# Norm scales moved from a VectorE multiply into the eviction of transposed x, with a re-ordered start and a re-ordered hand-over between the layers of a two-layer trunk

## The chip, the cores and the metric

One Trainium2 chip; the kernel runs on one of its cores. The metric is the device time of one execution in microseconds (us), the median of several runs. Each core has five engines with a queue of instructions each: PE (TensorE, matrix products; PEld is its weight load), DVE (VectorE), ACT (ScalarE), POOL (GpSimd) and SP (SyncE, which here only issues DMAs). They meet in semaphores.

## The reference

```python
x = x + hybrid_mixer(rmsnorm(x, g_mix), w_in, b_f, mix_gain, w_out, cos, sin)   # two layers
h = rmsnorm(x, ffn_norms[i])
x = x + (swiglu(h, *ffn_params[i]) if i % 2 == 0 else moe_swiglu(h, *ffn_params[i]))
...
return rmsnorm(x, final_norm)

def rmsnorm(x, g):
    y = xf * lax.rsqrt(jnp.mean(xf * xf, axis=-1, keepdims=True) + EPS)
    return (y * g.astype(jnp.float32)).astype(x.dtype)
def swiglu(h, w1, w3, w2):
    return (jax.nn.silu(h @ w1) * (h @ w3)) @ w2
```

x is 256 tokens by 1024 columns in float32. A mixer is one input projection (q, k, v for 16 heads and five forget-gate logits), three kinds of causal attention, a norm, and an output projection. Layer 0 has a dense feed-forward part of width 3584 ("the dense part"), layer 1 a router and eight experts of the same width, two for each token.

## The kernel before

**Products.** Each float32 product is made of three: an operand is cut into a rounded part (`hi`) and the rest (`lo`), and PE runs hi·hi, hi·lo and lo·hi (L1136, L1137, L1138). Weights come by DMA as tiles of 1 MB into six buffers `raw`; ACT copies half a tile into `w_hi` (`cut_hi`, L346), DVE subtracts it for `w_lo` (`cut_lo`, L351). Seven half tiles may be cut ahead. One half tile feeds 12 products in the mixer (`half_product`) and the dense part, which is a stage of s = 0, 1, 2 ...

**Norms.** The left operand of each projection is the transposed, scaled x. A stage number 0 to 5 counts these operands: 0 and 3 are the input projections of layers 0 and 1, 2 the dense part, 5 the router and the experts, 1 and 4 the attention outputs. DVE multiplies x by the norm's gain vector, one weight a column (`gained`, L704, into `h`), PE transposes `h` in pieces of 128 x 128 (`transpose_tokens`, L1122) into four PSUM banks, ACT copies each bank into `hT_hi` (`copy_transposed`, L472) and DVE makes `hT_lo` (L741). The inverse root mean square of each token (`sum_squares`, L698; `root` on ACT; `inverse_root` on DVE) is not in that path: it scales the product's result later. The gain vectors come by DMA from POOL, one at a time.

**Order of the work.** Every engine's program is written out by hand, in one fixed order, and so are the loads on SP, which wait only for free buffers. The work is: loads and the first norm; the mixer of layer 0 (24 half tiles of input projection with the attention steps between them, among them `forget`, 32 products with 10 columns after s = 1, L1171; then the output projection); the dense part of 42 tiles in 7 groups (w1, w3, then later w2 of a group; `silu`, `hidden`, `transpose_hid`, `hid_hi`, `hid_lo` carry a group's values from one to the other); the mixer of layer 1; the router; eight experts in a loop; the final norm. The results of w2 gather in banks 4 to 7 and are added to x at the end of the dense part (L965), those of the output projection are added to x by half (L921).

Of the kernel before, what the change touches and what calls it, by code (L numbers as in the profile page):

```python
# [37 lines left out]
P = 128  # L38
# [37 lines left out]
C_ID, C_LT, C_ONE, C_IOTA = 0, 128, 256, 384  # L76
# [60 lines left out]
def hybrid_trunk(nc, a, out):  # L137
    ctx = ExitStack()
    with ctx:
# [36 lines left out]
        before = const[:, C_LT:C_LT + P]  # L176
        ones = const[:, C_ONE:C_ONE + P]
# [30 lines left out]
        y_lo = in_work("y_lo", o, [P, D])  # L208

# [39 lines left out]
        const_in, x_in, small_in = sem("const_in"), sem("x_in"), sem("small_in")  # L249
# [4 lines left out]
        h_ready = sem("h_ready")  # L254
# [36 lines left out]
        def linker(eng, s):  # L291
# [3 lines left out]
            def link(ins):  # L295
# [14 lines left out]
        hid_before_cut = {2 * (up_tile(g + 1) + 1 if g + 1 < NG else down_tile(g)) + CUT_SLOTS: g for g in range(NG)}  # L310
        expert_hid_before_cut = {2 * (up_tile(g + 1) + 1 if g + 1 < NG else down_tile(g) - 1) + CUT_SLOTS: g
                                 for g in range(NG)}
# [5 lines left out]
        def turned(stage, b):  # L318


            return bank[(4, 5, 2, 3)[b] if stage % 3 == 0 else 4 + b]
# [18 lines left out]
        def cut_hi(act, m, trip=0):  # L340

            n = m // 2
            act.wait_ge(tile_in[n % RAW_SLOTS], 16 * transfers(n) + per_trip(trip, 16 * (PER_FFN // RAW_SLOTS)))
# [42 lines left out]
        def _(sp):  # L386
# [10 lines left out]
            sp.dma_start(wr[:, :, :], a["router"]).then_inc(small_in, 16)  # L397
            for layer in range(2):
                for i in range(MIX_TILES):
                    load(MIX0[layer] + i, a[f"l{layer}_mix"][i])  # L400
# [43 lines left out]
        def _(pool):  # L444
            order = ("l0_norm_mix", "l0_mix_gain", "l0_norm_ffn", "l1_norm_mix", "l1_mix_gain", "l1_norm_ffn",
                     "final_norm")

            freed = ((h_ready, 4), (y_ready, 2), (h_ready, 8), (h_ready, 12), (y_ready, 4), (h_ready, 16))
            link = linker(pool, pool_chain)
            for i, name in enumerate(order):  # L450
# [3 lines left out]
                if i in (1, 4):  # L454

                    if i == 1:
                        pool.wait_ge(const_in, 16)
                    for beta, (kind, b) in enumerate(BLOCKS):
                        if kind == "qk" and b:
                            pool.wait_ge(proj_by_dve, 6 * (i // 3) + beta + 1)  # L460
                            rotate(pool, link, b, 1, rope_by_pool)
# [3 lines left out]
        def _(act):  # L465
            link = linker(act, act_chain)

            def copy_transposed(stage, banks=range(4)):

                for b in banks:  # L470
                    act.wait_ge(tr_done, 4 * stage + b + 1)
                    act.copy(hT_hi[:, 2 * b:2 * b + 2, :], turned(stage, b)[:, :].rearrange("p (k t) -> p k t", k=2)  # L472
                             ).then_inc(hT_hi_done, 1)
# [12 lines left out]
            def mixer(layer):  # L486
                n0 = MIX0[layer]
                if not layer:

                    root(0, rstd_x)  # L490
                act.wait_ge(wf_in, 32 * (layer + 1))
                act.copy(wf_cut[:, :, 0, :], wf[:, :, :]).then_inc(wf_hi_done, 1)
                if not layer:
                    for m in halves(0):
                        cut_hi(act, m)
                copy_transposed(3 * layer)
                if not layer:
                    for m in halves(1):
                        cut_hi(act, m)
                    act.wait_ge(small_in, 16)  # L500
                    act.copy(wr_cut[:, :, 0, :], wr[:, :, :]).then_inc(wr_hi_done, 1)
                else:
                    root(3, rstd_x)
                for s in range(4, CUT_SLOTS):
# [65 lines left out]
            def hid_hi(count, trip, tokens):  # L570

                for t in range(tokens):
                    act.wait_ge(hid_tr_done, count + t + 1 + per_trip(trip, NG))
                    cols = CH * (P if tokens == TT else CAP)
                    of = t if tokens == TT else count % 2
                    act.copy(hidT_hi[:, of, 0:cols], turned_hid(t, tokens)[:, 0:cols]).then_inc(hidT_hi_done, 1)
# [8 lines left out]
            for m in range(4, 2 * PER_FFN + 4):  # L585

                if m in hid_before_cut:
                    hid_hi(TT * hid_before_cut[m], 0, TT)
# [10 lines left out]
            act.wait_ge(rstd_ready, 6)  # L599
            for t in range(TT):  # L600
# [14 lines left out]
            def expert(pass_no, e, last):  # L615

                trip = moe_trip(pass_no, e)
                for m in range(CUT_SLOTS, 2 * PER_FFN + CUT_SLOTS):
                    if m in expert_hid_before_cut:
                        hid_hi(TT * NG + expert_hid_before_cut[m], trip, 1)  # L620
# [908 lines left out]
```

## Time and profile before

| | |
|---|---|
| time, median of 3 runs | 1619.97 us (1618.86 to 1621.32) |
| profiled execution: its own time | 1620.46 us |
| profiled execution: span of the core | 1618.7 us |
| PE busy | 1546.3 us, 96% of the span |
| DVE busy | 1256.6 us, 78% |
| ACT busy | 1020.5 us, 63% |
| the eight experts | from 605.7 to 1603 us |

A line of the profile names the line of the kernel that issued an instruction, its engine and operation, then what it writes and reads; a helper's line gathers all its callers. "Idle before" is time in which the engine stood still just before, and what ended it. PEclk is the TensorE clock that was granted as a share of full speed: 1.00 is 2.4 GHz, 0.50 is 1.2 GHz. The time lies 1.8 us above the span.

### The profile page before, as it was taken

How to read it: one execution, taken by the hardware profiler on the slowest of the kernel's cores; microseconds unless marked ns; L12 is line 12 of the kernel's file. 1: busy time of each engine (PE TensorE's matmuls, PEld its weight loads, DVE VectorE, ACT ScalarE, POOL GpSimd, SP SyncE). 2: the span in 40 equal slices, each digit the busy share in tenths (PEclk: the TensorE clock that was granted, in tenths of full speed). 3: DMA queues.
4: the chain of work that ended last, by engine and by line, in shares of the span. 5: the costliest groups of instructions: out<-in, count | busy, mean ns of one | idle time of the engine just before them, and what ended most of it. 6: DMA issues, size and time to landing. Idle time of an engine off the chain costs nothing.

```text
span 1618.7 us, 21282 instructions
## 1 busy us (share of the span) xinstructions
PE 1546.3 (96%) x7128; PEld 1200.1 (74%) x7128; DVE 1256.6 (78%) x1557; ACT 1020.5 (63%) x1237; POOL 18.7 (1%) x47
## 2 busy tenths in 40 slices
PE   5997999999899779999999999999999999999996
PEld 4776788888677657777777777777777777777774
DVE  5665754454566579989989989989989989988996
ACT  4453444444245337777777777777777777777774
POOL 0010000000001000000000000000000000000000
PEclk9997999999799779999999999999999999999998
DMA  9331555555332238989999989988988999998991
GB/s 368 110 127 65 193 185 182 182 182 182 117 130 105 70 113 314 369 333 348 361 351 348 369 334 350 372 333 342 379 336 340 378 351 336 361 359 344 358 367 74
DMA packets 61547, 437.69 MB, mean 270 GB/s; under 512 B 7220, under 2 KB 7220, under 8 KB 8884
## 3 DMA queue, kind: packets, MB, share of 16 engines
q1 hardware_dynamic: 60484, 433.31, 71.4%
q0 software_dynamic: 1008, 3.67, 0.6%
q8 instruction: 31, 0.51, 0.1%
q14 instruction: 24, 0.20, 0.0%
HBM read 435.91 MB, written 1.05 MB: 270 GB/s over the span
## 4 chain that ended last, share of the span: by engine, by line
PE 89%; DVE 7%; issue 2%; ACT 1%; DMA 1%; DVEq 0%; SPq 0%; ACTq 0%
PE bank L1136 27%; PE bank L1138 26%; PE bank L1137 26%; PE bank L1373 2%; DVE w_lo L351 2%; PE bank L1299 1%; PE bank L1384 1%; DVE hid L817 1%; ACT w_hi L346 1%; PE bank L1220 1%; PE bank L1233 1%; PE bank L1219 1%; DMA const<-in_const 1%; PE bank L1251 1%; PE bank L1250 0%
## 5 line engine op out<-in xcount | busy, mean ns | idle before, releaser
L351 DVE TENSOR_TENSOR w_lo<-raw,w_hi 128x1024 fp32r<-128x1024 f32 x820 | 986.7, 1223 | 226.1 <-ACT w_hi L346 211.7
L346 ACT CAST w_hi<-raw 128x1024 fp32r<-128x1024 f32 x820 | 854.7, 1051 | 417.8 <-PE bank L1138 417.5
L1136 PE MATMUL bank<-w_hi,hT_hi 128*112 128x512 f32 (+1 forms) x1376 | 553.8, 403 | 6.2 <-DVE hT_lo L741 2.9
L1138 PE MATMUL bank<-w_hi,hT_lo 128*112 128x512 f32 (+1 forms) x1376 | 544.7, 396 | 0.0
L1137 PE MATMUL bank<-w_lo,hT_hi 128*112 128x512 f32 (+1 forms) x1376 | 543.9, 395 | 0.0
L1136 PEld LDWEIGHTS bank<-w_hi,hT_hi 128*112 128x112 f32 (+1 forms) x1376 | 248.5, 181 | 79.8 <-issue 4.9
L1138 PEld LDWEIGHTS bank<-w_hi,hT_lo 128*112 128x112 f32 (+1 forms) x1376 | 248.0, 180 | 72.5
L1137 PEld LDWEIGHTS bank<-w_lo,hT_hi 128*112 128x112 f32 (+1 forms) x1376 | 248.6, 181 | 67.7
L1136 PE MATMUL bank<-w_hi,hidT_hi 128*112 128x512 f32 (+1 forms) x560 | 222.6, 398 | 4.2 <-DVE hidT_lo L948 4.2
L1138 PE MATMUL bank<-w_hi,hidT_lo 128*112 128x512 f32 (+1 forms) x560 | 221.4, 395 | 0.0
L1137 PE MATMUL bank<-w_lo,hidT_hi 128*112 128x512 f32 (+1 forms) x560 | 221.0, 395 | 0.0
L1136 PEld LDWEIGHTS bank<-w_hi,hidT_hi 128*112 128x112 f32 (+1 forms) x560 | 99.4, 178 | 37.1 <-DVE w_lo L351 4.5
L1138 PEld LDWEIGHTS bank<-w_hi,hidT_lo 128*112 128x112 f32 (+1 forms) x560 | 99.5, 178 | 30.7
L1137 PEld LDWEIGHTS bank<-w_lo,hidT_hi 128*112 128x112 f32 (+1 forms) x560 | 99.4, 178 | 29.8
L1122 PE MATMUL bank<-const,h_tok 128*128 128x128 f32 x96 | 18.5, 363 | 33.9 <-DVE h_tok L704 21.9
L568 ACT ACTIVATE hid<-bank 112x512 f32<-112x512 f32 x56 | 33.5, 599 | 18.2 <-PE bank L1138 18.2
L948 DVE TENSOR_TENSOR hidT_lo<-bank,hidT_hi 128x448 fp32r<-128x448 f32 (+1 forms) x70 | 43.6, 631 | 0.0
L472 ACT CAST hT_hi<-bank 128x512 fp32r<-128x512 f32 x24 | 12.5, 597 | 48.0 <-PE bank L1122 48.0
L1122 PEld LDWEIGHTS bank<-const,h_tok 128*128 128x128 f32 x96 | 15.6, 190 | 36.2 <-issue 15.4
L1299 PEld LDWEIGHTS bank<-const,hid 112*128 112x128 f32 (+1 forms) x280 | 33.1, 140 | 8.9
L520 ACT ACTIVATE hid<-hid,small 128x128 f32<-128x128 f32 x64 | 28.6, 448 | 15.0 <-DVE small L821 14.8
L939 DVE TENSOR_TENSOR hid<-hid,bank 112x512 f32<-112x512 f32 x56 | 38.1, 680 | 0.0
(179 smaller groups left out, 740.9 us busy)
## 6 DMA issues: line engine op xcount, KB each, us to landing
raw<-in_l_experts SPq DMA_DIRECT2D x336, 1024.0 KB, 4.8
raw<-in_l_ffn SPq DMA_DIRECT2D x42, 1024.0 KB, 4.9
raw<-in_l_mix SPq DMA_DIRECT2D x32, 1024.0 KB, 4.9
const<-in_const SPq DMA_DIRECT2D x1, 1168.5 KB, 9.1
x_res<-in_x SPq DMA_DIRECT2D x1, 1024.0 KB, 4.9
gain<-in_l_norm_mix POOLq DMA_DIRECT2D x2, 512.0 KB, 6.5
gain<-in_l_mix_gain POOLq DMA_DIRECT2D x2, 512.0 KB, 6.0
gain<-in_l_norm_ffn POOLq DMA_DIRECT2D x2, 512.0 KB, 3.8
```

The lines of the kernel that those rows point to most:

```text
L346: act.copy(w_hi[:, m % CUT_SLOTS, :], raw_half(m)).then_inc(hi_done, 1)
L351: dve.tensor_tensor(w_lo[:, m % CUT_SLOTS, :], raw_half(m), w_hi[:, m % CUT_SLOTS, :].bitcast(F32), ALU.subtract).then_inc(cut_done, 1)
L520: ins = act.activation(row, row, ACT.Exp, bias=negmax[:, hh, t:t + 1], accum_out=rowsum[:, t, hh:hh + 1])
L568: act.activation(hid[0:rows, t, :], bank[t][0:rows, :], ACT.Silu, scale=scale).then_inc(silu_done, 1)
L939: dve.tensor_tensor(hid[0:CAP, t, :], hid[0:CAP, t, :], bank[2 + t][0:CAP, :], ALU.mult).then_inc(hid_done, 1)
L948: dve.tensor_tensor(hidT_lo[:, of, 0:cols], turned_hid(t, tokens)[:, 0:cols], hidT_hi[:, of, 0:cols].bitcast(F32), ALU.subtract).then_inc( ...
L1122: ins = pe.transpose(turned(stage, k // 2)[:, c0:c0 + P], h[:, t, k * P:(k + 1) * P], ident)
L1136: pe.matmul(out, a_hi, hi, start=first, stop=False)
L1137: pe.matmul(out, a_hi, lo, start=False, stop=False)
L1138: return pe.matmul(out, a_lo, hi, start=False, stop=last)
L1299: ins = pe.transpose(turned_hid(t, tokens)[:, c * width:(c + 1) * width], hid[0:width, t, c * P:(c + 1) * P], ident[0:width, 0:width])
L1373: ins = pe.matmul(bank[4 + half][:, k * CAP:(k + 1) * CAP], h[:, t, kk * P:(kk + 1) * P], rows, start=(t == 0), stop=(t == TT - 1))
```

## The change

For stages 0, 2, 3 and 5 PE transposes x itself. The gains lie in `const` as columns (one per partition, `gain_of`), and the multiply is done in the two evictions: ACT writes `hT_hi` with `scale=gain`, DVE makes `hT_lo` with one scalar_tensor_tensor, each as two instructions of 256 columns for a bank in place of one of 512. Transposes go bank by bank and in two halves (`transpose_x`), the second half of stages 0 and 3 behind the first half tile of products. `h` is still made by DVE for stage 5 alone, where the experts gather from it, behind the copies (`gained`).

The first loads are re-ordered: the identity and the gains (90 KB of `const`), half of x, half of weight tile 0, the rest of both, then tiles 1 and 2, the rest of `const`, tiles 3 to 5, and the router's weights. The sum of squares of stages 0 and 3 comes behind the copies. In the dense part odd groups keep their turned values in a second buffer (`hidT2`, laid over the mixer's work area); the last group is turned one tile earlier; and the last w2 tile is worked bank by bank, each bank followed by its addition to x (`add_down`), with the first transposes of stage 3 ahead of the last bank. POOL loads four gain vectors in place of seven. In the program of the experts' loop no instruction is added, taken or moved.

```diff
+        def gain_of(stage, k):
+            return const[:, C_GAIN + stage * KD + k:C_GAIN + stage * KD + k + 1]
...
+        def turned_values(g, t, tokens):
+            if tokens == TT:
+                return (hidT2_hi[:, t, :], hidT2_lo[:, t, :]) if g % 2 else (hidT_hi[:, t, :], hidT_lo[:, t, :])
...
-            return bank[(4, 5, 2, 3)[b] if stage % 3 == 0 else 4 + b]
+            return bank[(4, 6, 2, 3)[b] if stage % 3 == 0 else 4 + b]
...
-            sp.dma_start(x[:, :, :], a["x"].rearrange("b (t p) d -> p (b t) d", p=P)).then_inc(x_in, 16)
-            sp.dma_start(const[:, :], a["const"]).then_inc(const_in, 16)
+            sp.dma_start(const[:, 0:C_FIRST], a["const"][:, 0:C_FIRST]).then_inc(first_in, 16)
+            sp.dma_start(x[:, :, 0:WIDE], x_rows[:, :, 0:WIDE]).then_inc(x_in, 16)
+            sp.dma_start(raw[:, 0, 0:HALF_TILE], a["l0_mix"][0][:, 0:HALF_TILE]).then_inc(half_in, 16)
+            sp.dma_start(x[:, :, WIDE:D], x_rows[:, :, WIDE:D]).then_inc(x_rest_in, 16)
+            sp.dma_start(raw[:, 0, HALF_TILE:TILE], a["l0_mix"][0][:, HALF_TILE:TILE]).then_inc(tile_in[0], 16)
...
+                    for k in range(2):
+                        ins = act.activation(hT_hi[:, 2 * b + k, :], turned(stage, b)[:, k * S:(k + 1) * S], ACT.Copy,
+                                             scale=gain_of(stage, 2 * b + k))
+                    ins.then_inc(hT_hi_done, 1)
...
+            add_down(0, 0)
+            add_down(0, 1)
+            add_down(1, 0)
+            copy_transposed(3, (0, 1))
+            add_down(1, 1)
+            dve.wait_ge(x_ready, 8)
+            mixer(1)
+            sum_squares(0, link)
+            copy_transposed(5, (2, 3))
             for t in range(TT):
-                for half in range(2):
-                    xs = x[:, t, half * 512:(half + 1) * 512]
-                    link(dve.tensor_tensor(xs, xs, bank[4 + 2 * t + half][:, :], ALU.add))
-                    gained(3, t, half)
-            norm_products(3, range(4))
-            mixer(1)
-            norm_products(5, (2, 3), behind=[2 * FFN0[1] + m for m in (4, 5)])
+                gained(t)
+            sum_squares(1, link)
+            variance(5, TT)
...
+            def transpose_x(stage, half, ready, value):
+                pe.wait_ge(ready, value)
+                for b in (2 * half, 2 * half + 1):
+                    for t in range(TT):
+                        for k in (2 * b, 2 * b + 1):
+                            ins = turn_chunk(stage, x, t, k)
+                    ins.then_inc(tr_done, 1)
...
+                    if s == 0:
+                        transpose_x(3 * layer, 1, *((x_ready, 8) if layer else (x_rest_in, 16)))
...
+                    if kind == "w2" and tokens == TT and j == PER_FFN - 1:
+                        for out in range(2):
+                            for t in range(TT):
+                                hi, lo = turned_values(g, t, TT)
+                                for c, m in enumerate(halves(n)):
...
+                                if out == 1 and t == 0:
+                                    transpose_x(3, 0, x_ready, 6)
...
-                    if j == down_tile(NG - 2) + (1 if tokens == TT else 0):
+                    if j == down_tile(NG - 2):
                         transpose_hid(NG - 1)
```

On DVE, at the very start of the program, stood the two sums of squares, then the multiplies by the gain, and only then the first weights (`w_lo`).

```order
L698 ISA hid,small<-x_res 128x1024
L698 ISA small 128x1
L698 ISA hid,small<-x_res 128x1024
L698 ISA small 128x1
L685 TENSOR_SCALAR small<-small 128x2
L749 TENSOR_TENSOR w_forget_cut<-w_forget,w_forget_cut 128x8x5
L704 TENSOR_TENSOR h_tok<-x_res,gain 128x512 x4
L351 TENSOR_TENSOR w_lo<-raw,w_hi 128x1024 x2
```

On the same engine at the same place now (L780 makes `hT_lo`, L372 is `cut_lo`, L737 a sum of squares):

```order
L780 SCALAR_TENSOR_TENSOR hT_lo<-bank,const,hT_hi 128x256 x2
L372 TENSOR_TENSOR w_lo<-raw,w_hi 128x1024
L780 SCALAR_TENSOR_TENSOR hT_lo<-bank,const,hT_hi 128x256 x2
L372 TENSOR_TENSOR w_lo<-raw,w_hi 128x1024
L780 SCALAR_TENSOR_TENSOR hT_lo<-bank,const,hT_hi 128x256 x2
L372 TENSOR_TENSOR w_lo<-raw,w_hi 128x1024
L780 SCALAR_TENSOR_TENSOR hT_lo<-bank,const,hT_hi 128x256 x2
L794 TENSOR_TENSOR w_forget_cut<-w_forget,w_forget_cut 128x8x5
L737 ISA hid,small<-x_res 128x1024
```

The multiplies are gone, the copies of the four banks stand first with a half tile's `w_lo` between each, and the sums of squares moved behind the cut of the forget weights.

On PE, at the end of the dense part, all transposes of stage 3 followed the last product of the last w2 tile (before):

```order
L1136 MATMUL bank7<-w_hi,hidT_hi 128x512
L1137 MATMUL bank7<-w_lo,hidT_hi 128x512
L1138 MATMUL bank7<-w_hi,hidT_lo 128x512
L1122 MATMUL bank4<-const,h_tok 128x128 [waits h_ready]
L1122 MATMUL bank4<-const,h_tok 128x128
L1122 MATMUL bank5<-const,h_tok 128x128 x2
L1122 MATMUL bank2<-const,h_tok 128x128 x2
L1122 MATMUL bank3<-const,h_tok 128x128 x2
```

On PE at that place now (bank 7 is the last bank of the dense result, bank 0 the first product of layer 1):

```order
L1218 MATMUL bank5<-w_hi,hidT_lo 128x512
L1186 MATMUL bank4<-const,x_res 128x128 [waits x_ready]
L1186 MATMUL bank4<-const,x_res 128x128 x3
L1186 MATMUL bank6<-const,x_res 128x128 x4
L1216 MATMUL bank7<-w_hi,hidT_hi 128x512
L1217 MATMUL bank7<-w_lo,hidT_hi 128x512
L1218 MATMUL bank7<-w_hi,hidT_lo 128x512
...
L1216 MATMUL bank0<-w_hi,hT_hi 128x512 [waits cut_done,hT_done]
```

The first eight transposes moved ahead of the six products of bank 7; the other eight come after the first 12 products of layer 1.

On DVE, between the mixer of layer 1 and the router (L973 copies the router's logits), before:

```order
L921 TENSOR_TENSOR x_res<-x_res,bank 128x512
L704 TENSOR_TENSOR h_tok<-x_res,gain 128x512
L698 ISA hid,small<-x_res 128x1024
L698 ISA small 128x1
L741 TENSOR_TENSOR hT_lo<-bank,hT_hi 128x512 x2
L698 ISA hid,small<-x_res 128x1024
L698 ISA small 128x1
L685 TENSOR_SCALAR small<-small 128x2
L351 TENSOR_TENSOR w_lo<-raw,w_hi 128x1024 x2
```

On DVE at that place now (L973 is now the addition to x, L742 the multiply that makes `h`):

```order
L973 TENSOR_TENSOR x_res<-x_res,bank 128x512 x2
L737 ISA hid,small<-x_res 128x1024
L737 ISA small 128x1
L780 SCALAR_TENSOR_TENSOR hT_lo<-bank,const,hT_hi 128x256 x4
L742 TENSOR_TENSOR h_tok<-x_res,gain 128x1024 x2
L737 ISA hid,small<-x_res 128x1024
L737 ISA small 128x1
L724 TENSOR_SCALAR small<-small 128x2
L372 TENSOR_TENSOR w_lo<-raw,w_hi 128x1024 x2
```

The multiplies left the place ahead of the copies, and all of `h`, 2 x 1024 columns, is made between the copies and the second sum of squares.

## Rows read from the trace of the kernel before

**Rows 1.** The page, part 1: busy us, share of the span, instructions of each engine.

```profile
PE 1546.3 (96%) x7128; PEld 1200.1 (74%) x7128; DVE 1256.6 (78%) x1557; ACT 1020.5 (63%) x1237; POOL 18.7 (1%) x47
```

**Rows 2.** By windows, the experts: length, PE, PEld, DVE, ACT, POOL, PEclk, DMA, GB/s.

```profile
605.70:1603.00 997.30, 995.84 (x4560) 760.05 (x4560) 896.28 (x863) 756.38 (x805) 0.00 (x0) 1.00 0.91 344
```

**Rows 3.** The chain that ended last, 0 to 40 us: start, length, what.

```profile
1.27 9.09 DMA const<-in_const
10.51 1.23 DVE hid L698
20.16 0.50 PE bank L1136
26.02 3.55 PE bank L1171 x32
36.78 0.69 ACT work L539
```

**Rows 4.** By windows, as rows 2: the start.

```profile
0.00:4.40 4.40, 0.00 (x0) 0.00 (x0) 0.00 (x0) 1.28 (x1) 0.87 (x5) 1.00 0.50 176
4.40:10.00 5.60, 0.00 (x0) 0.00 (x0) 0.00 (x0) 0.00 (x0) 0.00 (x0) 1.00 0.92 360
20.10:25.60 5.50, 5.44 (x23) 4.43 (x24) 5.50 (x9) 5.50 (x7) 0.00 (x0) 1.00 1.00 416
29.40:32.70 3.30, 3.30 (x9) 2.63 (x10) 1.64 (x4) 0.00 (x0) 0.00 (x0) 0.50 1.03 425
```

**Rows 5.** Groups of instructions, shapes apart: busy us, mean ns, idle before.

```profile
L346 ACT CAST w_hi<-raw 128x1024 fp32r<-128x1024 f32 x820 | 854.7, 1051 | 417.8 <-PE bank L1138 417.5 <-issue 0.2
L351 DVE TENSOR_TENSOR w_lo<-raw,w_hi 128x1024 fp32r<-128x1024 f32 x820 | 986.7, 1223 | 226.1 <-ACT w_hi L346 211.7 <-DVE work L843 0.2
L520 ACT ACTIVATE hid<-hid,small 128x256 f32<-128x256 f32 x32 | 15.8, 495 | 0.0
L472 ACT CAST hT_hi<-bank 128x512 fp32r<-128x512 f32 x24 | 12.5, 597 | 48.0 <-PE bank L1122 48.0
L800 DVE SCALAR_TENSOR_TENSOR h_tok<-bank,small,const 128x256 f32<-128x256 f32 x10 | 4.8, 484 | 0.4
```

**Rows 6.** PE in order of time, 177 to 186 us, into the dense part.

```profile
179.80 0.49 PE L1136 MATMUL bank<-w_hi,hT_hi 128*128 128x512 f32 x1 [1.25 <-DVE hT_lo L741]
185.91 0.50 PE L1136 MATMUL bank<-w_hi,hT_hi 128*128 128x512 f32 x1 [0.24 <-DVE w_lo L351]
```

**Rows 7.** DVE and PE in order of time, end of the dense part.

```profile
393.08 1.41 DVE L936 SCALAR_TENSOR_TENSOR hid<-bank,small,hid 128x512 f32<-128x512 f32 x2 [0.44 <-PE bank L1138]
404.08 1.03 PE L1299 MATMUL bank<-const,hid 128*128 128x128 f32 x8
407.89 0.59 PE L1136 MATMUL bank<-w_hi,hidT_hi 128*128 128x512 f32 x1 [2.78 <-DVE hidT_lo L948]
420.94 0.69 DVE L965 TENSOR_TENSOR x_res<-x_res,bank 128x512 f32<-128x512 f32 x1 [6.04 <-PE bank L1138]
```

**Rows 8.** PE in order of time, the first products of layer 1 and of its `forget`.

```profile
428.54 0.80 PE L1136 MATMUL bank<-w_hi,hT_hi 128*128 128x512 f32 x1 [0.19 <-DVE hT_lo L741]
435.82 0.17 PE L1171 MATMUL bank<-w_forget_cut,hT_hi 128*128 128x10 f32 x1
```

**Rows 9.** By windows, as rows 2: stretches at half clock.

```profile
407.90:411.60 3.70, 3.70 (x9) 2.96 (x10) 0.00 (x0) 0.00 (x0) 0.00 (x0) 0.54 0.03 13
439.80:445.80 6.00, 6.00 (x16) 4.71 (x16) 1.64 (x4) 0.52 (x1) 0.00 (x0) 0.51 0.43 161
131.70:148.40 16.70, 10.63 (x50) 9.91 (x49) 10.19 (x31) 2.03 (x6) 0.60 (x1) 0.50 0.03 10
```

**Rows 10.** The chain that ended last, from the mixer of layer 1 to the router.

```profile
582.51 0.70 DVE x_res L921
587.76 1.13 DVE hid L698
592.07 0.42 DVE work L973
```

More of the change, by code:

```diff
@@ L488, in mixer @@
                 if not layer:
-                    root(0, rstd_x)
+                    act.wait_ge(first_in, 16)
+                copy_transposed(3 * layer, (0, 1))
+                if not layer:
+                    for m in halves(0):
+                        cut_hi(act, m)
+                copy_transposed(3 * layer, (2,))
+                if not layer:
+                    cut_hi(act, 2)
+                copy_transposed(3 * layer, (3,))
                 act.wait_ge(wf_in, 32 * (layer + 1))
@@ L493, in mixer @@
                 if not layer:
[L494 to L499, printed above, removed]
+                    cut_hi(act, 3)
+                cut_hi(act, 2 * n0 + 4)
+                root(3 * layer, rstd_x)
+                if layer:
                     act.wait_ge(small_in, 16)
                     act.copy(wr_cut[:, :, 0, :], wr[:, :, :]).then_inc(wr_hi_done, 1)
-                else:
-                    root(3, rstd_x)
-                for s in range(4, CUT_SLOTS):
+                for s in range(5, CUT_SLOTS):
                     cut_hi(act, 2 * n0 + s)
@@ L740, in copy_transposed @@
                     dve.wait_ge(hT_hi_done, 4 * stage + b + 1)
+                    if stage % 3 != 1:
+                        for k in range(2):
+                            ins = dve.scalar_tensor_tensor(
+                                out=hT_lo[:, 2 * b + k, :], in0=turned(stage, b)[:, k * S:(k + 1) * S],
+                                scalar=gain_of(stage, 2 * b + k), in1=hT_hi[:, 2 * b + k, :].bitcast(F32),
+                                op0=ALU.mult, op1=ALU.subtract)
+                        ins.then_inc(hT_done, 1)
+                        continue
                     dve.tensor_tensor(hT_lo[:, 2 * b:2 * b + 2, :], turned(stage, b)[:, :].rearrange("p (k t) -> p k t", k=2),
@@ L772, in mixer @@
                                       ).then_inc(wr_cut_done, 1)
-                for s in range(4, CUT_SLOTS):
+                for s in range(5, CUT_SLOTS):
                     cut_lo(dve, 2 * n0 + s)
@@ L787, in cumulate @@
                     dve.wait_ge(forget_ln, layer + 1)
+                    if not layer:
+                        dve.wait_ge(const_in, 16)
                     link(dve.tensor_scalar(fox[:, 0, :], fox[:, 0, :], 0.0, None, ALU.min))
@@ L920, in mixer @@
                         xs = x[:, t, half * 512:(half + 1) * 512]
[L921 to L922 removed]
+                        dve.tensor_tensor(xs, xs, bank[2 * half + t][:, :], ALU.add).then_inc(x_ready, 1)
                     if half == 0:
@@ L1161, in mixer @@
                 n0 = MIX0[layer]
-                transpose_tokens(3 * layer, h_ready, 8 * layer, 2)
+                if not layer:
+                    transpose_x(0, 0, x_in, 16)
                 def forget():
```

198 lines of the change are left out of this document (122 added, 76 removed).

## The prediction

> **What bounds the kernel now.** I read the page first: PE is busy 96% of the span [rows 1], and by windows 995.84 of the experts' 997.30 us at full clock [rows 2]. The change leaves that stretch's program as it is, so it can act only in the first 606 us, where PE waits or runs at the lower of its two clock levels (1.2 in place of 2.4 GHz). There I followed the chain that ended last, and PE in order of time where it stands still. At the start the chain waits for the load of `const`, which lands at 1.27 + 9.09 = 10.36 us, then runs through DVE's sums and multiplies; the first product stands at 20.16 us [rows 3]. At the entrance of the dense part PE stops for 1.25 and 0.24 us [rows 6], near its end for 2.78 us; at the hand-over to layer 1 the last product's result is added from 420.94 us on [rows 7], and the next product starts at 428.54 [rows 8]. At the router DVE alone is the chain from 582.51 to 592.07 us [rows 10].
>
> PE's prices: 23 products in 5.44 us at PEclk 1.00 [rows 4] are 0.233 us each (they overlap): 12 of a half tile 2.8 us, 24 of a tile 5.6. At 0.50, 9 take 3.30 us [rows 4] and 16 take 6.00 [rows 9]; I take 0.42, so 0.19 more a product. Eight transposes take 1.03 us with their tail [rows 7], 0.9 until the next product can start.
>
> **The eviction pair.** ACT now empties a bank with two instructions of 256 columns and a per-partition scale. The nearest row is an activation of 256 columns with a per-partition operand, 0.495 us; the one copy before took 0.597 [rows 5]. The pair is 0.99 us end to end, some 0.87 if the second starts a little before the first ends, as products and casts in a row do. DVE's pair is 2 x 0.484 = 0.97 at most [rows 5], 0.87 with overlap. I take 0.87 for both. The old `hT_lo` was one instruction of about 0.7, so a bank's way from PE to ready costs about 0.4 us more where PE waits for it; banks that turn ready while PE multiplies hide that.
>
> **Start.** The bytes ahead of the first transposes fall from const and x (2.2 MB) to 0.09 + 0.52 = 0.61 MB. By 4.4 us 176 GB/s x 4.4 = 0.77 MB had come [rows 4], a part of it POOL's gain vector, so I put half of x at 4.5 us. At 0.36 to 0.42 MB per us [rows 4] half of tile 0 lands at 5.9, the rest of x at 7.2, the other half tile at 8.8, tile 1 at 11.3, tile 2 at 13.8, the rest of const at 16.4. Then, by engine: transposes 4.5 to 5.4; ACT evicts banks 0 and 1 from 5.0 to 6.7 and cuts (1.05 [rows 5]) until 7.7; DVE has `hT_lo` at 6.8 and `w_lo` (1.22 [rows 5]) at 9.0. First product at 9.0, not 20.16. s = 0 until 11.8, eight transposes until 12.7, s = 1 until 15.5. DVE meanwhile works down bank 1, half tile 1 (11.2), bank 2 (14.1), half tile 2 (15.4), bank 3 (16.2), the forget weights (16.4). So `forget` starts at 16.45, after 1 us of idle PE, and ends about 3.7 us later at 20.15 (29.57 before [rows 3]). Behind it the clock stood at 0.50 for nine products [rows 4], 9 x 0.19 = 1.65 us lost; I leave that as it is. s = 2 and 3 are done at 20.15 + 5.6 + 1.65 = 27.4; before, ACT took their result at 36.78 [rows 3]. **-9.4 us.** The sums of squares (1.23 each [rows 3]) now stand behind the forget weights; with two cuts they carry the token scales to about 22.3 us and the scaling of the forget logits to 26.5, ahead of 27.4. Their new wait for the rest of x (7.2) is long over. Const's late rest (16.4) is first used after 27 us, by DVE and later by POOL's rotations; without that cover both would wait one for one. Bounds: the bytes allow 4.0 for half of x; tiles half a tile late and DVE a pair or two behind cost 2 us: -7.5 to -10.4.
>
> **Splitting the loads.** The rows show the queue full at 416 to 425 GB/s with several transfers in line [rows 4]. The Trainium skill (DMA: Bandwidth & Descriptors, Bandwidth) asks for transfers of at least 1 MiB and gives 78% of peak for 1 MB, less for smaller ones. By the page, four half loads at 0.34 MB per us (an estimate from its 78% of 435 GB/s) would land 1.2 us later, and the start would give -8.2.
>
> **Into the dense part.** PE waits for the first bank of the second half. It is complete after 4 transposes, not 6 (-0.2), and costs 0.4 more; the second sum of squares, the table load and the next cut stand behind the pairs, so the stall of 0.24 us grows likewise. **+0.4** (0 to 0.8). The transposes of the first half have two half tiles or more of products as cover; the multiplies removed there were hidden too.
>
> **The last group of the dense part.** Its values are ready on DVE at 394.5 and are turned at 404.08; PE then waits 2.78 us [rows 7] and runs nine products at 0.54 of the clock [rows 9], 1.65 us lost. Turned one tile (5.6 us) earlier, the copies lie under a tile of products. **-4.4** (-2.8 if the clock falls there anyway).
>
> **Hand-over.** From the start T of the last tile: banks 4 and 6 are done at T + 2.8 and added to x by T + 3.6, bank 5 is done at 4.2, eight transposes at 5.1, bank 7 at 6.5. Meanwhile bank 4 gets its `hT_hi` (5.6) and `hT_lo` (6.45): the first product of layer 1 starts at T + 6.5, with no margin but no wait. Behind that DVE has bank 6, the last addition (8.0), two sums (10.5), banks 2 and 3 (12.4) and the forget weights; PE's new wait for the last addition comes at 9.3, s = 1 behind it at 10.2, `forget` at 13.0. Before, T = 407.89 + 1.65 + 5.6 = 415.14 and `forget` at 435.82 [rows 8], 20.7 us; now 13.0. **-7.7**, of which 435.82 - 428.54 - 5.6 = 1.7 is half clock. Bounds: pairs at full price and a late addition let PE wait up to 0.8, and the clock may still fall: -5.2 to -7.7. The half clock behind this `forget` cost 16 x 0.19 = 3.0 us [rows 9]; I leave it, between 0 and that.
>
> **Router.** DVE is the chain [rows 10], so each of its instructions counts. The additions end at 582.51 + 1.3 = 583.8, the first sum at 585.2, the four copies (which wait for ACT's pairs) at 587.0; `h`, two multiplies of 1024 columns in place of two of 512, ends at 589.3 (priced as `w_lo`'s 1.22 [rows 5], less overlap), the second sum at 590.6, and variance, two cuts and root take 3.2 as before (588.9 to 592.07): 593.8 against 592.07. **+1.8** (+0.8 to +2.5). PE's router products come 1 us earlier and gain nothing, since their result waits for DVE.
>
> **Sum.** -9.4 + 0.4 - 4.4 - 7.7 + 1.8 = -19.3 on the profiled execution's 1620.46 gives 1601.2 us. That execution lies 0.5 above the median of the runs; I forecast 1601.0.
>
> **Rivals.** *The first products run at half clock.* Some 4 us without work lie between the first transposes and the first product. Against it: after 20 us with hardly any work on PE the rows show 1.00 from 20.10 us on [rows 4]. For it: near 408 and at 131.7 us the clock fell in or after a lull [rows 9]. Twelve products cost 2.3 us more and eight transposes 0.9, less the 1 us that PE waits for `forget` anyway: 1603.2. The Trainium skill (TensorE: Matmul & The Clock Gate, Part 1) calls the lower clock the default, which work releases; by that rule this rival comes true, though before 20.16 us the trace does not follow it. Chance 0.17.
>
> *The wait of the last group or of the hand-over comes back*, because a semaphore is met later than its instructions suggest, as with DVE's copies behind the third addition. Against it: DVE stood idle for 6.04 us ahead of 420.94 [rows 7]. It would give back 4 to 6 us: 1606. Chance 0.08.
>
> *Slower.* The clock could stay at 0.50 through the input projection of layer 0, since the gaps before s = 1 and `forget` come early. Each us at 0.50 loses 0.45, so 43 us of it eat the gain; all 24 half tiles would lose 24 x 12 x 0.19 = 55: 1656. Against it: under dense products half clock ended after 3.3 to 6.0 us [rows 4, 9]; the long stretch of 16.7 us held only 10.63 us of PE work, in small pieces [rows 9]. Chance 0.02.
>
> *It does nothing*, within 0.2%: the loads would have to end the start's wait as late as before, and DVE the hand-over's. 0.02. My forecast: 0.71.
>
> **How the numbers follow.** The likeliest case gives 1601.0. All bounds at their best (-10.4, 0, -4.4, -7.7, +0.8, and -1.5 for half of the clock behind the second `forget`) make -23.2: 1597. At their worst, -7.5 + 0.8 - 2.8 - 5.2 + 2.5 = -12.2: 1608. The range 1596.5 to 1608 takes in the first rival and half of the second. A difference of 0.2% (3.2 us) is about what can be told from none here. Faster 0.96, within it 0.02, slower 0.02.
>
> **What the new profile would show.** First product near 9 us; s = 3 done near 27; no wait ahead of the last two w2 tiles; 13 to 14 us from the last w2 tile to `forget`; the copy of the router's logits 11.3 us after the last two additions begin, not 9.6; experts 997 us long. I am wrong if half of x lands later than 6 us, if DVE is more than 2 us behind at `forget`, or if the clock falls in places where it did not.

## The result, and the profile after

The changed kernel takes 1611.95 us in the median of 5 runs (1609.07 to 1612.69), the kernel before 1619.97 (1618.86 to 1621.32); the ratio is 0.9942, 95% interval 0.9931 to 0.9953. It is faster, by 8.0 us between the medians and 9.4 by the ratio, where 19 were forecast, and 1611.95 lies outside the range. The profiled execution took 1610.52 us with a span of 1608.7 (1620.46 and 1618.7 before), so the two traces differ by 10.0 us. The page's first row answers to [rows 1]; PE's busy time hardly moved, 1546.3 before:

```profile
PE 1546.9 (96%) x7128; PEld 1197.2 (74%) x7128; DVE 1251.6 (78%) x1559; ACT 1024.6 (64%) x1253; POOL 17.1 (1%) x44
```

The chain of the start (start, length, what; compare [rows 3]). The chain no longer runs through the constants' load, but through the first half of weight tile 0:

```profile
1.68 7.42 DMA raw<-in_l_mix
...
11.58 0.77 PE bank L1216
12.34 0.43 PE bank L1217
...
20.51 3.74 PE bank L1252 x32
...
31.53 0.70 ACT work L576
```

The half tile lands at 9.10 us, the first product starts at 11.58, the products step by 0.43 until 14.7, and ACT takes the result of s = 3 at 31.53: 5.25 us earlier than 36.78, not 9.4. By windows (as [rows 4]; length, PE, PEld, DVE, ACT, POOL, PEclk, DMA, GB/s):

```profile
5.00:7.00 2.00, 1.94 (x8) 1.57 (x8) 0.00 (x0) 0.75 (x2) 0.00 (x0) 1.00 0.96 254
9.00:11.00 2.00, 0.00 (x0) 0.00 (x0) 0.80 (x1) 1.04 (x1) 0.00 (x0) 1.00 1.08 426
11.58:14.70 3.12, 3.12 (x7) 2.45 (x8) 1.86 (x3) 1.04 (x1) 0.00 (x0) 1.00 1.01 423
```

Between 5 and 7 us, with the first half tile and GpSimd's gain vector under way, the DMA engines are busy 0.96 and move 254 GB/s; I had counted on 360 to 420. Between 9 and 11 us, with the second halves of x and of tile 0 under way, they move 426. The last row warns of the clock's column: it says 1.00, yet seven products begin in 3.12 us, the step of the half clock. The trace's first record of the clock stands at 14.73 us, so ahead of that the 1.00 is not a measurement.

Into the dense part, PE in order of time (in brackets its idle time; compare [rows 6]): 1.47 and 0.41 us for 1.25 and 0.24, so +0.39.

```profile
175.52 0.50 PE L1216 MATMUL bank<-w_hi,hT_hi 128*128 128x512 f32 x1 [1.47 <-DVE hT_lo L780]
181.81 0.50 PE L1216 MATMUL bank<-w_hi,hT_hi 128*128 128x512 f32 x1 [0.41 <-DVE w_lo L372]
```

The chain at the end of the dense part and into layer 1 (compare [rows 7, 8]). The last group is turned at 395.34, products run on to 411.68, x is turned, layer 1 multiplies at 413.96 and `forget` starts at 420.72; no long wait is left:

```profile
395.34 0.87 PE bank L1382 x8
...
413.96 0.50 PE bank L1216
...
420.72 3.47 PE bank L1252 x32
```

And at the router (compare [rows 10]). The copy of the logits follows the additions by 11.2 us, 9.6 before; the gather then takes 6.93, 5.74 before:

```profile
567.24 1.30 DVE x_res L973 x2
...
578.45 0.42 DVE work L1041
...
585.05 6.93 PE bank L1473 x32
...
593.33 0.48 PE bank L1216
```

At the additions the new trace is 15.3 us ahead, at the first expert product 12.4 (593.33; 605.75 before), at the end 10.0. Part of the gain is thus lost in the experts, in which the change leaves every instruction as it was. Equal marks of the program show it: the turn of a group of the dense part (every six tiles) and the scatter behind an expert. Before, then after:

```profile
202.97 0.87 PE bank L1299 x8
...
375.37 0.87 PE bank L1299 x8
...
617.14 1.39 PE bank L1384 x6
...
1493.07 1.40 PE bank L1384 x6
```

```profile
198.95 0.87 PE bank L1382 x8
...
371.98 0.87 PE bank L1382 x8
...
604.77 1.38 PE bank L1484 x6
...
1482.85 1.39 PE bank L1484 x6
```

Five turns take 173.03 us, 34.61 each; before 172.40, 34.48 each. Seven experts take 878.08, 125.44 each; before 875.93, 125.13 each. The rate is lower throughout.

### The profile page after: what moved, and what is told of

It reads as the page before. It is cut to its first block, busy times and chain, and to the rows that moved or that the text cites. A ratio compares the mean times of both kernels' runs of the same rounds, so it can differ in the third digit from the quotient of the medians.

```text
span 1608.7 us, 21294 instructions
## 1 busy us (share of the span) xinstructions
PE 1546.9 (96%) x7128; PEld 1197.2 (74%) x7128; DVE 1251.6 (78%) x1559; ACT 1024.6 (64%) x1253; POOL 17.1 (1%) x44
## 4 chain that ended last, share of the span: by engine, by line
PE 90%; DVE 6%; issue 2%; ACT 1%; DMA 0%; DVEq 0%; SPq 0%; ACTq 0%
PE bank L1216 27%; PE bank L1217 27%; PE bank L1218 27%; PE bank L1473 2%; DVE w_lo L372 2%; PE bank L1382 2%; PE bank L1484 1%; DVE hid L869 1%; ACT w_hi L367 1%; PE bank L1186 1%; PE bank L1301 1%; PE bank L1314 1%; PE bank L1300 1%; PE bank L1332 1%; PE bank L1331 0%
## 5 line engine op out<-in xcount | busy, mean ns | idle before, releaser
L372 DVE TENSOR_TENSOR w_lo<-raw,w_hi 128x1024 fp32r<-128x1024 f32 x820 | 986.7, 1223 | 222.5 <-ACT w_hi L367 213.2
L1216 PE MATMUL bank<-w_hi,hT_hi 128*112 128x512 f32 (+1 forms) x1376 | 555.7, 404 | 10.2 <-DVE w_lo L372 5.0
L1382 PE MATMUL bank<-const,hid 112*128 112x112 f32 (+1 forms) x280 | 37.9, 261 | 0.0
L557 ACT ACTIVATE hid<-hid,small 128x128 f32<-128x128 f32 x64 | 28.6, 448 | 13.5 <-DVE small L873 13.3
L613 ACT CAST hidT_hi<-bank 128x448 fp32r<-128x448 f32 (+1 forms) x70 | 36.8, 536 | 0.7 <-PE bank L1382 0.7
L505 ACT ACTIVATE hT_hi<-bank,const 128x256 fp32r<-128x256 f32 x32 | 12.7, 475 | 38.1 <-PE bank L1186 38.1
```

The source lines that it names most:

```text
L372: dve.tensor_tensor(w_lo[:, m % CUT_SLOTS, :], raw_half(m), w_hi[:, m % CUT_SLOTS, :].bitcast(F32), ALU.subtract).then_inc(cut_done, 1)
L557: ins = act.activation(row, row, ACT.Exp, bias=negmax[:, hh, t:t + 1], accum_out=rowsum[:, t, hh:hh + 1])
L613: act.copy(turned_values(g, t, tokens)[0][:, 0:cols], turned_hid(t, tokens)[:, 0:cols]).then_inc(hidT_hi_done, 1)
L1216: pe.matmul(out, a_hi, hi, start=first, stop=False)
L1382: ins = pe.transpose(turned_hid(t, tokens)[:, c * width:(c + 1) * width], hid[0:width, t, c * P:(c + 1) * P], ident[0:width, 0:width])
```

## The experiments

Two questions were open. Are the products slower because their operands lie at other addresses, or because of the new program? And is the start late because of GpSimd's transfer, the small loads, or the clock? All times are medians; "before" is the kernel before on the same chip. The groups of runs were on different chips, so where two changed kernels are compared across chips, the ratios count as much as the times.

| kernel | us, lowest to highest (runs) | before | ratio, 95% interval |
|---|---|---|---|
| before again | 1621.48 (1) | 1621.54 | |
| after again | 1610.70, 1608.44 to 1612.08 (4) | 1621.54 | 0.9930, 0.9913 to 0.9947 |
| gain late | 1610.05, 1607.48 to 1610.68 (4) | 1621.54 | 0.9927, 0.9911 to 0.9944 |
| loads whole | 1613.06, 1612.88 to 1613.43 (4) | 1621.54 | 0.9950, 0.9933 to 0.9967 |
| old addresses | 1606.58, 1605.44 to 1608.10 (4) | 1620.36 | 0.9918, 0.9902 to 0.9935 |
| before, padded 192 bytes | 1624.45, 1623.39 to 1625.44 (9) | 1620.36 | 1.0027, 1.0016 to 1.0037 |
| before, padded 128 bytes | 1628.87 (1) | 1621.77 | |
| before, padded 256 bytes | 1621.57 (1) | 1621.77 | |
| late turn | 1615.99, 1614.04 to 1617.58 (9) | 1620.36 | 0.9973, 0.9963 to 0.9983 |
| hand-over undone | 1614.22, 1613.98 to 1616.65 (5) | 1620.99 | 0.9958, 0.9944 to 0.9972 |
| router order | 1609.53, 1607.80 to 1609.85 (4) | 1620.36 | 0.9932, 0.9915 to 0.9948 |
| combined | 1604.57, 1602.19 to 1605.69 (4) | 1621.77 | 0.9905, 0.9888 to 0.9921 |
| combined, busy | 1603.56, 1603.25 to 1604.96 (4) | 1621.77 | 0.9899, 0.9882 to 0.9915 |
| busy, fitted | 1601.78, 1600.17 to 1602.67 (4) | 1620.99 | 0.9879, 0.9862 to 0.9895 |
| forget spread | 1602.77, 1600.29 to 1604.18 (4) | 1620.99 | 0.9890, 0.9874 to 0.9907 |

**Both kernels once more.**

> The kernel before, unchanged, for a second profile. If the rate of the products belongs to the kernel, the six-tile turn of the dense part takes 34.49 us again; if it differs from one execution or one chip to the next, it comes out near 34.6 here as it did in the changed kernel's profile, and the span shifts by 0.3% with it.

> The changed kernel, unchanged, for a second profile beside the kernel before on the same chip. If the rate belongs to the kernel: six-tile turn 34.61 us again, expert turn 125.4, about 8.0 us gained on the kernel before. If it belongs to the execution: 34.49 and 125.0, and about 2.4 us more gained in that profile. In both, first product near 11.6 and result of the first stage's turn near 31.5.

In new executions five dense turns take 172.38 us before (204.73 to 377.11) and 173.03 after; seven experts 875.27 and 877.97. The rate belongs to the kernel. The chain of the kernel before shows something else:

```profile
20.07 0.80 PE bank L1136
20.86 0.43 PE bank L1137
```

Its first products also run at the half clock here. In the one trace from which I predicted they did not [rows 3, 4].

**Addresses or program?** The 48 new columns of `const` push every tensor allocated behind it 192 bytes further in its partition.

```diff
-const = sb("const", [P, C_END])
+const = sb("const", [P, C_END - 6 * KD])      # norm scales no longer in it
 ...
 counts = sb("counts", [1, 16], I32)
+gains = sb("gains", [P, 6 * KD])               # behind all others
```

> The changed kernel, but the 48 columns of norm scales stand in a tensor of their own behind all others, so that every other tensor keeps the address it had in the kernel before; the scales come by a small transfer that ScalarE issues. Theory A, the products' step depends on where their operands lie in SBUF: the six-tile turn of the dense part takes 34.49 us again and an expert 125.05, and the time falls by about 4 us below the changed kernel's 1610.7. Theory B, the step comes from the changed program itself: 34.61 and 125.42 stay, and the time is within 1 us of 1610.7.

```diff
 (kernel before)
-const = sb("const", [P, C_END])
+const = sb("const", [P, C_END + 48])           # 48 columns that nothing uses
```

> The kernel before with 48 unused columns behind its constants and nothing else changed. Theory A (addresses): the six-tile turn takes 34.61 us instead of 34.49, an expert 125.42 instead of 125.05, and the time rises by about 4 us. Theory B (program): 34.49 and 125.05, time the same within 1 us.

The first and last marks in the chains of the kernel with the old addresses (dense turns, then experts):

```profile
200.72 0.87 PE bank L1384 x8
...
373.11 0.87 PE bank L1384 x8
...
603.75 1.40 PE bank L1486 x6
...
1479.02 1.40 PE bank L1486 x6
```

and of the experts in the padded kernel before:

```profile
618.70 1.38 PE bank L1384 x6
...
1496.84 1.39 PE bank L1384 x6
```

Old addresses bring back 34.48 and 125.04 us. The time is 4.1 us below 1610.70, but on another chip; by the ratios it is 2 us below the changed kernel's second group of runs and 4 below its first. Padding alone, in the old program and on one chip, makes 125.45 and 34.61 and adds 4.1 us. Theory A is shown from both sides. The price follows from the marks: 8 experts x 0.40 + 7 dense turns x 0.13, about 4 us. Two other paddings (32 and 64 columns in the same line) ask which shifts are harmless:

> The kernel before with 32 unused columns behind its constants: all tensors behind them lie 128 bytes further in each partition. The changed kernel moved them by 192 bytes and slowed the products' step from 233.3 to 234.3 ns. If the shift has to be a multiple of 128 bytes: the six-tile turn stays at 34.49 us and an expert at 125.05. If it has to be a larger multiple, or if any shift slows: 34.6 and 125.4.

> The kernel before with 64 unused columns behind its constants, a shift of 256 bytes. If a multiple of 128 or of 256 bytes keeps the step: 34.49 us and 125.05. If any shift slows it: 34.6 and 125.4.

Padded by 128 bytes, dense turns and experts:

```profile
204.74 0.87 PE bank L1299 x8
...
377.07 0.87 PE bank L1299 x8
...
618.72 1.38 PE bank L1384 x6
...
1500.88 1.38 PE bank L1384 x6
```

Padded by 256 bytes, the experts:

```profile
618.77 1.40 PE bank L1384 x6
...
1494.08 1.40 PE bank L1384 x6
```

128 bytes leave the dense turn at 34.47 but make an expert 126.02 us, a full microsecond more; 256 bytes change nothing (125.04, and 34.48 a dense turn). Neither of my two readings of the first (all kept, or all slowed as by 192) came true. Dense and expert products differ in their stationary width (128 and 112 columns); which operand's address it is was not tried.

**The start: GpSimd's transfer or small loads?**

```diff
 # GpSimd, ahead of its first transfer
+pool.wait_ge(tile_in[0], 16)
```

> The changed kernel, but GpSimd starts its first transfer (the 0.5 MB gain vector of the mixer) only when the first weight tile is in. Theory A, the gain vector takes a share of the transfer rate from the first loads: half of tile 0 lands about 1.2 us earlier (near 7.9) and the other half of x with it, the first product comes near 10.4, the time falls by about 1 us. Theory B, the small rows of the split loads move slowly whatever is beside them: landings stay at 9.1 and 11.8, first product 11.6, the time is the same within 0.5 us.

```diff
 # SyncE
-sp.dma_start(x[:, :, 0:WIDE], ...)
-sp.dma_start(raw[:, 0, 0:HALF_TILE], ...)
-sp.dma_start(x[:, :, WIDE:D], ...)
-sp.dma_start(raw[:, 0, HALF_TILE:TILE], ...)
+sp.dma_start(x[:, :, :], ...)
+sp.dma_start(raw[:, 0, :], ...)
```

> The changed kernel with the two splits undone: x in one transfer, weight tile 0 in one transfer behind it, the rest as changed. Theory A (the gain vector's share): the bytes count, so x lands near 7.5 and all of tile 0 near 11.8, the first product comes at about 14 and the time rises by about 2.4 us. Theory B (small rows are slow): x lands near 6.5 and the whole tile near 9.5, the first product comes near 11.8, and the time is the same or up to 1 us less.

The chain with the late gain vector, and its half tiles in the list of DMA issues (KB each, median us from issue to landing; 8.2 in the unchanged kernel's second profile):

```profile
1.21 3.75 DMA x_res<-in_x
...
6.28 1.63 ACT hT_hi L507 x4
7.91 0.94 ACT w_hi L367
...
10.25 0.77 PE bank L1218
```

```profile
raw<-in_l_mix SPq DMA_DIRECT2D x2, 512.0 KB, 6.4
```

The first half tile now lands at 7.2 us, 1.9 earlier, before ACT is free at 7.91, and the first product starts 1.26 us earlier than in the unchanged kernel's second profile (11.51). So theory A's 1.2 came true for the product; the time fell by 0.65, inside the runs' scatter. What holds the product now is no load of weights: ACT starts its pairs at 6.28, where I had 5.0, because half of x landed at 4.96 (4.5) and the first four transposes took 1.10 us, the eight 1.94 for 1.03 in [rows 7]. The transfer rate of this kernel, and then that of the kernel with whole loads:

```profile
5.00:7.00 2.00, 1.91 (x8) 1.56 (x8) 0.00 (x0) 0.72 (x2) 0.00 (x0) 1.00 0.76 241
7.00:9.00 2.00, 0.03 (x1) 0.00 (x0) 1.00 (x3) 1.84 (x4) 0.00 (x0) 1.00 1.05 419
```

```profile
5.00:7.00 2.00, 0.27 (x2) 0.30 (x3) 0.00 (x0) 0.00 (x0) 0.00 (x0) 1.00 0.97 389
```

Between 5 and 7 us whole loads move 389 GB/s. The split loads move 254, and 241 when GpSimd's transfer is held back, so the first half tile is slow by itself. Small rows as such, theory B, are not the reason: the other halves of x and of tile 0 have the same rows, and with them under way the engines move 419 GB/s here (7 to 9 us) and 426 in the changed kernel (9 to 11 us). Why the first half tile is slow stays open. Whole tile 0 lands at 10.31 and the first product comes at 12.78, between the two forecasts, and the kernel is 2.4 us slower. Splitting loses transfer rate there and still pays, since the first products need only half.

The Trainium skill says that the DMA engines alternate between the queues packet by packet (DMA: Bandwidth & Descriptors, Queues, rings and completion order). The 8.2 us beside GpSimd's transfer, and 6.4 without it, agree with that. The Trainium skill also says that transfers should be 1 MiB or more (same page, Bandwidth). 389 against 241 GB/s agrees with it; 419 and 426 with half loads under way do not.

**The last group and the hand-over, each undone alone.**

```diff
 # late turn: dense part only
-if j == down_tile(NG - 2):
+if j == down_tile(NG - 2) + 1:
     transpose_hid(NG - 1)
```

> The changed kernel with one part undone: the last group of the dense part is turned one tile later again, as before. By the prediction's steps the wait ahead of the last two tiles comes back and costs 4.4 us (with the half clock that followed it up to 6): first w2 product of the last group late, layer 1 starts 4.4 to 6 us later, time near 1615 to 1617. Rival: the tile-by-tile buffers alone hide it, and the time stays within 1 us of the changed kernel's.

```profile
405.46 1.21 DVE hidT_lo L1002 x2
406.71 0.50 PE bank L1217
...
425.85 3.47 PE bank L1253 x32
```

The wait is back on the chain: DVE's copies, then the last group at 406.71. From its turn at 374.07 to `forget` it takes 51.78 us where the changed kernel takes 48.74 (371.98 to 420.72): 3.0 us, without a half clock. The median is 4.0 above the changed kernel's first, 5.3 above its second (5 and 7 by the ratios). 3 are placed by the trace, which is of the fastest of the nine runs; where the rest lies is open.

```diff
 # hand-over undone
-if kind == "w2" and tokens == TT and j == PER_FFN - 1:
 ...
-elif kind == "w2":
+if kind == "w2":
 ...
-dve.wait_ge(down_done, 2 * half + t + 1)
+dve.wait_ge(half_used, 2 * (FFN0[0] + PER_FFN))
 ...
+transpose_x(3, 0, x_ready, 6)
 mixer(1)
```

> The changed kernel with one part undone: the last dense tile is worked as the others, all four sums into x wait for its end, and x is turned for layer 1 behind the first two of them. Theory of the prediction: TensorE then waits for two sums (1.30), the turn (0.45 of it new), an eviction pair (0.84) and VectorE's pair (0.88), some 3.2 to 4 us between the last dense product and the first of layer 1, with up to 1.5 us of half clock behind it: time 1614 to 1616.5 where the changed kernel has 1610.7 to 1612. Rival: the sums and evictions were never on TensorE's path, and the time stays within 1 us.

```profile
414.55 1.29 DVE x_res L1017 x2
...
418.39 0.64 PE bank L1213
419.03 0.43 PE bank L1214
```

Two sums, turn, pair and pair stand on the chain as listed, 3.84 us until the first product, and the steps behind it are 0.43. The trace is of the slowest of its five runs. In it `forget` stands at 426.68, 53.27 us after the turn at 373.41, where the changed kernel takes 48.74: 4.5 us. The time is 1614.22, inside 1614 to 1616.5. Before, 7.6 us lay between the first sum and the first product of layer 1 (420.94 and 428.54 [rows 7, 8]). The other 3.8 belong to what this variant does not bring back: by the chain of the kernel before, the multiplies and two of the four sums. No run undoes these alone.

**The router.** VectorE's order, in place of scales first and cuts ahead of the root:

```diff
-for t in range(TT):
-    gained(t)
 sum_squares(1, link)
 variance(5, TT)
-for m in (4, 5):
-    cut_lo(dve, 2 * FFN0[1] + m)
+for t in range(TT):
+    gained(t)
 inverse_root(5, rstd_x, link)
 ...
+cut_lo(dve, 2 * FFN0[1] + 4)
 dve.wait_ge(mask_ready, 1)
 dve.wait_ge(pos_done, 1)
 ...
+cut_lo(dve, 2 * FFN0[1] + 5)
 cut_lo(dve, 2 * FFN0[1] + 6)
```

> The changed kernel with VectorE's work ahead of the router's logits reordered: the second sum of squares and the variance first, then the two products with the scale while ScalarE takes the root, and the two weight cuts (1.18 us each) behind the logits, one of them in the wait for the positions. If the router's +1.65 us are VectorE's queue, as read, the logits' copy starts about 2.2 us earlier (578.0 where the changed kernel's profile has 580.2) and the time falls by about 2.2 us. Rival: the late cuts hold up a tile's load or the first expert's products, and the gain is given back by the fifth half tile.

```profile
569.14 1.29 DVE x_res L973 x2
...
578.08 0.42 DVE work L1039
...
592.53 0.48 PE bank L1216
```

From additions to copy 8.94 us, from additions to the first expert product 23.4; 11.21 and 26.1 in the changed kernel. The queue is what it was read to be: 2.3 us come out of it, and 2.2 are left at the end, since the changed kernel's second profile, which reaches the additions at about the same time (569.00), took 1612.08 us and this one 1609.85. The medians alone do not show the gain: 1.2 us below the changed kernel's second group of runs and 2.4 below its first, but by the ratios 0.9932 against 0.9930 and 0.9942.

**Put together, and the clock of the start.**

> The changed kernel with the three findings put together: old addresses, GpSimd's first transfer behind the first weight tile, VectorE's router order. If they add: 1606.6 of the old addresses, less 1.0 for the start (first product 1.3 us earlier), less 2.2 for the router: about 1603.4. Rival: they overlap at the clock (a stretch that ends sooner falls back to the half clock later), and it stays at 1605 to 1606.

1604.57 lies between the sum, 1603.4, and the rival's 1605 to 1606, and the runs cover both: that the three add up fully is not shown. The next two kernels add repeated transposes of a part of x into a bank that nobody reads:

```diff
+def keep_busy(count):
+    for i in range(count):
+        pe.transpose(bank[7][:, (i % 4) * P:(i % 4 + 1) * P], x[:, 0, 0:P], ident)
 ...
 transpose_x(0, 0, x_in, 16)
+keep_busy(28)            # fitted: 16; and 24 (10) behind the second turn (s = 1)
```

> As the combined kernel, and TensorE repeats a transpose of x into an unused bank 28 times ahead of the first products and 24 times behind the second turn of x, where it otherwise waits. If the half clock of the first products and of the forget products comes from the idle engine ahead of them: the first twelve steps 0.23 apart instead of 0.43 (2.4 us less for those that are at the half clock now), the 32 forget products in 3.5 us instead of 4.8 to 5.4, and the time falls by 2.5 to 4 us. If the clock rises a set time after the load begins whatever is done before: the steps stay at 0.43 at first, and the time is the same within 0.7 us.

> As the combined kernel with repeated transposes, but 16 of them ahead of the first products (3.4 us at the half clock, which fit into the wait for the weights) and 10 behind the second half tile's products, ahead of the forget products. Theory A (the half clock of the start comes from the idle engine, and the first try merely had too many): first product near 10.1, full step from about 10.8, forget products from about 18.2 in 3.5 us, and result of the first stage about 2.8 us earlier than the first try's 31.7: time near 1601. Theory B (the start is bounded by loads and evictions): the result comes no earlier than 31 and the time stays at 1603 to 1604.5.

The first try's products step at 0.23 from the start, but its 28 transposes last to 11.9 us and hold up the first product (10.10 in the combined kernel): 1.0 us gained. Fitted:

```profile
10.09 0.47 PE bank L1220
10.56 0.23 PE bank L1221
...
28.67 0.70 ACT work L580
```

None of the three kernels that keep PE busy has a step of 0.43 in its first products; the nine other profiles of the changed kernel and its variants have 6 to 11 of them: theory A, the idle engine. The result is taken 4.1 us earlier than in the combined kernel (32.77), of which 2.8 us are left in the median: 1601.78, the fastest kernel of the study, 0.9879 of the kernel before.

```diff
-STEPS = {1: [("forget", 0)], 3: [("turn_forget", 0)],
+STEPS = {3: [("turn_forget", 0)],
 ...
-half_product(2 * n0 + s, (s % 4) * (KT // 2), hT_hi, hT_lo, [bank[t] for t in range(TT)])
+half_product(2 * n0 + s, (s % 4) * (KT // 2), hT_hi, hT_lo, [bank[t] for t in range(TT)],
+             behind=forget if s == 2 else None)
```

> As the kernel with fitted transposes, and the 32 narrow forget products of each layer no longer stand in a row but eight at a time between the wide products of the third half tile. If the half clock behind them comes from the row of narrow products: no step of 0.43 behind them in either layer, where 8 in each cost 1.6 us now; time 2 to 3.5 us below the kernel with fitted transposes. If it comes from something else at that place (the first work after a wait): the 0.43 steps stay, and the time is the same within 0.7 us.

Inconclusive. The time is the same within the runs' scatter. The half clock behind layer 1's `forget` is gone, but it is also missing in two kernels with the row undivided (old addresses, combined) and present in the changed kernel's other variants; in layer 0 PE waits for a weight tile that lands at 25.3 us, and the 0.43 steps stand behind that wait (30.6 to 34.3). What makes the clock fall behind these products stays open.

## Why the prediction was wrong, step by step

- **Start, -9.4: mis-sized, -5.25 measured.** The mechanism was right (first products on half a tile, bank pairs, chain through `forget`), and the pairs cost 0.84 and 0.88 us where I took 0.87. The step that failed is the first product at 9.0; it came at 11.58, and the 2.6 us have two halves. "At 0.36 to 0.42 MB per us half of tile 0 lands at 5.9": it landed at 9.10, and ACT, done with its pairs, stood idle for 1.25 us before it. I gave the full rate to SyncE's queue in a stretch in which GpSimd's gain vector was under way; holding that back returned 1.3 us. The other 1.3 stand ahead of ACT's pairs: "transposes 4.5 to 5.4" began at 5.06 and ran at the half clock, 1.94 us, so the pairs began at 6.25, not 5.0. The Trainium skill's price for transfers below 1 MiB (DMA: Bandwidth & Descriptors, Bandwidth) stood in a sentence of its own with 1.2 us; by the landing of the half tile it was 3.2, GpSimd's share included, and the later half loads paid nothing.
- **"The first products run at half clock", 0.17: it came true.** Some 1.5 us in the products, and part of the 1.3 at the transposes. I set the clock of [rows 4] against it, one execution, in which the first record of the clock stands at 19.04 us, right behind 16 transposes that ran from 15.38 to 19.03; so the 1.00 ahead of that showed nothing, and the release did follow work. The kernel before itself starts at the half clock in its second profile and in the three padded ones (8 or 9 steps). The Trainium skill's rule (TensorE: Matmul & The Clock Gate, Part 1) that the lower clock is the state of an idle engine, released by work, agrees with all three kernels that were kept busy; by it the forecast would have been the 1603.2 of this rival.
- **Into the dense part, +0.4: 0.39.**
- **Last group and hand-over, -4.4 and -7.7: -11.9 together**, from the lead of 3.4 us at the turn ahead of them to 15.3 at `forget` (420.56; 435.82 before [rows 8]). The last w2 tile starts at 407.30 (415.14 before), which is 4.4 of it, and `forget` 13.3 us later (20.7 before), which is 7.4. Undone alone the first costs 3.0 us by its trace and 4 to 7 by the medians and ratios, the second 4.5 by its trace and 2 to 5. By the traces that is 7.5 together, less than 11.9: in the one the half clock near 408 [rows 9] does not come back, in the other the multiplies and two of the sums. The rival's wait did not come.
- **Router, +1.8: 1.65 at the copy of the logits**, and 1.2 more that I had not listed: the gather of the first expert ran 6.93 us for 5.74, as PE stayed at the half clock longer. The mean granted clock of the gather is 0.53, 0.65 before.
- **"The change leaves that stretch's program as it is": true, and the inference failed.** "So it can act only in the first 606 us" does not follow, since 192 bytes more of constants moved the operands of all products. By the marks it costs about 4 us, the largest miss beside the start, and it was in none of my rivals. Between these two traces the experts lose 2.4 of them, as two experts of the kernel before took 125.36 us in its trace and not 125.04.

The lead of the new trace shows where the 19 us went: 5.25 us at the result of s = 3; 4.6 at the next product (33.05; 37.64 before), since two weight cuts on DVE hold up a copy of the result, and PE stands idle for 1.34 us and not 0.67; 4.3 at the first product of the dense part; 3.4 at its last equal turn, with slower products on the way; 15.3 at `forget` of layer 1; 13.6 at the copy of the logits; 12.4 at the first expert product; 10.2 at the last expert's scatter; 10.0 at the end. Hand-over, dense entrance and router are what was forecast within 0.3 us; the start, the gather and the slower products make the difference.

## What to carry to other kernels

Before a tensor in the middle of SBUF grows, look at what is allocated behind it: put new small tensors last, or pad by 256 bytes here, and compare a repeated stretch of products between the traces before looking for a cause in the schedule. Count every queue's bytes against an early load, and ask what ends the wait next when that load comes earlier: here 1.9 us of earlier landing gave 1.3. An idle TensorE can be given harmless work ahead of its first products, as much as fits into the wait and no more.

## What the runs showed of the hardware that was not expected

The address of operands changes a product's rate by tenths of a per cent: shifts by 0, 128, 192 and 256 bytes gave 34.48, 34.47, 34.61 and 34.48 us for a dense turn of six tiles, and 125.04, 126.02, 125.45 and 125.04 for an expert. The clock's column can read 1.00 while products step at 0.43 us (11.58 to 14.70), ahead of the trace's first clock record: the step is the safer witness. The same kernel before started with the half clock in one execution and without it in another. And loads of half rows were not slow as such: the first half tile moved at 241 to 254 GB/s, the next halves at 419 to 426.
